# Two value projections as seven block products instead of eight, with the weight differences on GpSimd

**Profiler page.** One profiled execution on the slowest core, in us unless ns is written; L12 is line 12 of the kernel. 1 busy time (PEld: TensorE's weight loads), 2 busy tenths in 40 slices (PEclk: granted clock), 3 DMA queues, 4 the chain that ended last, 5 costly groups with the idle time before them and its releaser, 6 DMA issues.

```text
span 1391.2 us, 17185 instructions
## 1 busy us (share of the span) xinstructions
PE 1270.6 (91%) x6328; PEld 784.6 (56%) x6328; DVE 812.6 (58%) x1694; ACT 436.0 (31%) x1065; POOL 652.6 (47%) x647
## 2 busy tenths in 40 slices
PE   9999999999999999999999999988787877887786
PEld 8887686648887686549655565633333333333232
DVE  0776377441566287352357774869988654444445
ACT  1533344111334334222234443333323232222223
POOL 0556667431646667432204455445444545445550
PEclk9999999999999999999999999999998989999999
DMA  9544335546444344647449999999999999999995
GB/s 373 214 167 167 136 119 216 203 160 222 157 167 183 122 160 175 247 147 269 164 174 415 421 372 421 410 422 421 421 420 422 420 422 420 421 421 421 421 420 244
DMA packets 54061, 406.77 MB, mean 292 GB/s; under 512 B 6213, under 2 KB 8666, under 8 KB 11610
## 3 DMA queue, kind: packets, MB, share of 16 engines
q0 software_dynamic: 37184, 268.45, 46.6%
q1 hardware_dynamic: 15706, 136.18, 25.5%
q10 hardware_dynamic: 1088, 1.05, 0.4%
HBM read 403.53 MB, written 1.07 MB: 291 GB/s over the span
## 4 chain that ended last, share of the span: by engine, by line
PE 35%; DMA 20%; DVE 8%; ACT 2%; issue 1%; POOL 0%; DVEq 0%; ACTq 0%; POOLq 0%
PE bank L1181 13%; DMA kM<-in_peer_uv,vM 8%; PE pj L746 7%; PE pj L782 5%; PE pj L1044 4%; PE pj L761 3%; DMA qM<-in_peer_uv,vM 3%; DMA b<-in_peer_uv,vM 2%; DMA yT<-in_peer_uv,vM 2%; DMA more_rows<-in_peer_uv,vM 2%; DMA ring<-in_peer_uv,vM 2%; DVE ring L2001 1%; DVE kM L2001 1%; ACT rope L1417 1%; PE bank L706 0%
## 5 line engine op out<-in xcount | busy, mean ns | idle before, releaser
L746 PE MATMUL pj<-xT,ring 128*128 128x256 f32 (+1 forms) x1568 | 318.4, 363 | 0.9 <-ACT hv L1351 0.4
L746 PEld LDWEIGHTS pj<-xT,ring 128*128 128x128 f32 x1568 | 276.6, 190 | 36.5 <-issue 2.6
L642 POOL TENSOR_SCALAR more_rows<-more_rows,lbt 128x256 f32<-128x256 f32 x168 | 175.7, 1046 | 16.4
L681 POOL DMA_INDIRECT ring<-in_peer_uv,vM x100 | 114.1, 1141 | 123.8 <-PE bank L1181 110.3
L2001 DVE SCALAR_TENSOR_TENSOR ring<-ring,memT 128x1024 f32<-128x1024 f32 x101 | 122.2, 1225 | 76.8 <-DMA ring<-in_peer_uv,vM 72.6
L1415 ACT ACTIVATE rope<-vM 128x1 f32<-128x1 f32 (+2 forms) x112 | 22.6, 202 | 382.0 <-DVE ring L2001 146.8
L782 PE MATMUL pj<-ring,yT 128*128 128x512 f32 x320 | 140.8, 594 | 0.0
L640 POOL TENSOR_SCALAR mod_part<-more_rows,lbt 128x256 f32<-128x256 f32 x24 | 23.8, 991 | 246.0 <-issue 121.0
L643 POOL TENSOR_TENSOR mod_part<-mod_part,more_rows 128x256 f32<-128x256 f32 x168 | 127.1, 756 | 14.0
L1181 PE MATMUL bank<-ring,tri 128*128 128x512 f32 x212 | 103.1, 631 | 24.0 <-ACT tri L1423 20.2
L1181 PE MATMUL bank<-ring,causal 128*128 128x512 f32 x188 | 90.3, 625 | 11.0 <-ACT causal L1423 11.0
(11 more groups left out here) (399 smaller groups left out, 2093.0 us busy)
## 6 DMA issues: line engine op xcount, KB each, us to landing
ring<-in_units SPq DMA_DIRECT2D x42, 2048.0 KB, 9.5
more_rows<-in_w_ada SPq DMA_DIRECT2D x24, 1024.0 KB, 4.9
ring<-in_units SPq DMA_DIRECT2D x2, 1536.0 KB, 7.7
home<-in_units SPq DMA_DIRECT2D x1, 2048.0 KB, 14.3
ring<-in_peer_uv,vM POOLq DMA_INDIRECT x100, 26.7
memT<-in_mem SPq DMA_DIRECT2D x2, 512.0 KB, 5.4
ring<-in_units SPq DMA_DIRECT2D x1, 1024.0 KB, 9.2
xT<-in_x_turned SPq DMA_DIRECT2D x1, 1024.0 KB, 11.1
```

Of the source, the lines that this page charges most:

```text
L642: do(g.tensor_scalar(mod_w[:, c, :], mod_w[:, c, :], silu_c[:, c:c + 1], None, ALU.mult))
L681: pool.indirect_dma_start(row_slot[k], None, d["peer_uv_2"], bass.IndirectOffsetOnAxis(ap=expert[:, t, j:j + 1], axis=0))\
L746: ins = nc.tensor.matmul(pj[s][0:n, 2 * m + first:2 * m + stop], ring[:, slot, at:at + n], act[:, c, first:stop], start=(c == 0), stop=(c ...
```

**Starting point.**

| | us |
|---|---|
| time, median of 3 (lowest to highest) | 1395.18 (1393.79 to 1396.90) |
| profiled execution | 1393.01 |
| its span | 1391.2 |
| TensorE busy, whole span | 1270.6 (91%) |
| TensorE busy, 120 to 180 us | 59.11 of 60 |
| TensorE busy, 180 to 240 us | 60.00 of 60 |
| TensorE busy, 420 to 480 us | 59.20 of 60 |
| GpSimd busy, 120 to 180 us | 40.83 of 60 |
| VectorE busy, 120 to 180 us | 28.21 of 60 |

**Reference program.**

```python
h = x @ w_in[l]                       # 256 x 1024 times 1024 x 5536
(hg_q, hg_f, hg_i, hg_gate, mla_cq, mla_ckv, mla_kr, mla_gate,
 mem_q, mem_gate) = jnp.split(h, IN_OFFSETS, axis=-1)
y_hg = _hgrn2_group(hg_q, hg_f, hg_i, lower_bounds[l], hgrn_out_norm[l])   # value = hg_i
...
mod = jnp.einsum('bd,de->be', jax.nn.silu(c), w_ada[l]) + b_ada[l]         # of the last block
```

**Change tried.** Both value units are now one product of 256 x 1024 by 1024 x 1024, cut into 2 x 2 blocks and computed with seven block products (Winograd's form of Strassen's scheme). GpSimd makes four sums of blocks of `xT` ahead of modulation piece 2 of each layer, three differences of weight blocks ahead of piece 4 and a fourth ahead of piece 5, the weights in place in the ring and in steps of 512 columns. TensorE runs the products in the order J3 J1, J5 J2, J6 J7, J4. The results are put together by VectorE with seven adds (JC, JU, JV, JW) and one copy by ScalarE (JA). I1 and I0 are now loaded one behind the other; MV comes where I1 was; some `LD` and `AD` tasks stand later in the order.

```diff
-            P1 L05 Y1 LD AD I0a P2 LD L06 LD S4 S5 P3 I0b Y2 AD Y3 AD P4 MV Y4 L07 P5 G0a L08 LD Y5 LD AD G0b MQ LD
-            AD HO0 S6 HO1 HN0 L11 GEa AD P6 S7 GEb S8 HN1 L12 LD I1 Y6 L13 P7 P8 S9 L14 Y7 G1a G1b P9 Y8 AD L15 LD L16
+            P1 L05 Y1 LD AD J3 J1 P2 LD L06 LD S4 S5 P3 J5 J2 Y2 AD Y3 P4 J6 J7 Y4 L07 P5 J4 G0a L08 Y5 AD G0b MQ LD LD AD HO0 S6 HO1 HN0 L11 GEa LD AD P6 S7 GEb S8 HN1 L12 MV LD AD Y6 L13 P7 P8 S9 L14 Y7 G1a G1b P9 Y8 AD L15 LD L16
...
-    Db04 Y0 L04 P1 Db05 Da07 S3 Db06 Y1 AD L05 P2 P3 L06 S4 P4 S5 Y2 AD P5 Db07 Y3 Da08 AD Y4 Db08 L07 Y5 L08
+    Db04 Y0 L04 P1 Db05 Da07 S3 Db06 Y1 AD L05 P2 P3 L06 S4 P4 S5 JC Y2 AD P5 Db07 Y3 Da08 JU JV Y4 Db08 L07 JW Y5 L08
...
+            def sums_of_blocks(l):
+
+                x11, x12, x21, x22 = x_blocks()
+                s1, s2, s3, s4 = [sums_of_x[:, k, :, :] for k in range(4)]
...
+                do(g.tensor_tensor(s1, x21, x22, ALU.add))
+                do(g.tensor_tensor(s2, s1, x11, ALU.subtract))
+                do(g.tensor_tensor(s3, x11, x21, ALU.subtract))
+                do(g.tensor_tensor(s4, x12, s2, ALU.subtract), "x_sums")
+
+            def in_chunks(dst, first, second, done):
+
+                for c in range(DC // 2):
+                    do(g.tensor_tensor(dst[:, c, :], first[:, c, :], second[:, c, :], ALU.subtract),
+                       done if c == DC // 2 - 1 else None)
+
+            def sums_of_values(l, last):
+
+                w11, w12, w21, w22 = value_blocks(l)
+                if last:
+                    pool.wait_ge(sem("j_product2"), l + 1)
+                    in_chunks(w21, w21, w22, "j_weights4")
+                    return
+                for name in ("I1", "I0"):
+                    n = UNIT[l, name]
+                    pool.wait_ge(sem(f"ring_load{n % RING}"), ring_loads(n))
+                in_chunks(w12, w12, w11, "j_weights1")
+                pool.wait_ge(sem("j_product3"), l + 1)
+                in_chunks(w22, w22, w12, "j_weights2")
+                pool.wait_ge(sem("j_product1"), l + 1)
+                in_chunks(w11, w22, w11, "j_weights3")
...
             for j in range(N_MOD_PIECES):
+                l, piece = j // (N_MOD_PIECES // DEPTH), j % (N_MOD_PIECES // DEPTH)
+                if piece == 2:
+                    sums_of_blocks(l)
+                if piece == 4:
+                    sums_of_values(l, False)
+                if piece == 5:
+                    sums_of_values(l, True)
                 pool.wait_ge(sem("mod_load"), 16 * (j + 1))
...
+            def values_product(l, task):
...
+                a0, a1, b0, b1 = [pj[s][:, half * COLS:(half + 1) * COLS] for s in (1, 0) for half in range(2)]
+                k = int(task[1])
+                if k == 3:
+                    loaded(l, "I1")
+                    pe.wait_ge(sem("pj_free1"), BIG[l, "J"][1])
+                    pe.wait_ge(sem("x_sums"), l + 1)
+                elif k == 1:
+                    loaded(l, "I0")
+                elif k == 5:
+                    pe.wait_ge(sem("pj_free0"), BIG[l, "J"][0])
+                    pe.wait_ge(sem("j_weights1"), l + 1)
+                elif k == 6:
+                    pe.wait_ge(sem("j_weights2"), l + 1)
+                    pe.wait_ge(sem("j_copied1"), l + 1)
+                elif k == 7:
+                    pe.wait_ge(sem("j_weights3"), l + 1)
+                    pe.wait_ge(sem("j_seen2"), l + 1)
+                elif k == 4:
+                    pe.wait_ge(sem("j_weights4"), l + 1)
+                    pe.wait_ge(sem("j_seen6"), l + 1)
+                    pe.sem_inc(sem("unit_done"), 1)
+                rows, w, dst = {3: (s4, w22, a1), 1: (x11, w11, a0), 5: (s1, w12, b0), 2: (x12, w21, b1),
+                                6: (s2, w22, a0), 7: (s3, w11, b1), 4: (x22, w21, a0)}[k]
+                for c in range(DC // 2):
+                    ins = nc.tensor.matmul(dst, rows[:, c, :], w[:, c, :], start=(c == 0), stop=(c == DC // 2 - 1))
...
-                    elif task in ("I0", "I1"):
-                        q = int(task[1])
-                        unit_done(act, l, task)
-                        do(a.copy(hv[:, :, q * COLS:(q + 1) * COLS], pj[s][:, :].rearrange("p (a n) -> p a n", a=TT)),
-                           *freed(l, task))
-                        act.sem_inc(sem("hv_ready"), 1)
+                    elif task == "JA":
+                        act.wait_ge(sem("j_product1"), l + 1)
+                        do(a.copy(hv[:, 1, COLS:], pj[1][:, 0:COLS]), "j_copied1")
...
+                        if task == "JC":
+                            dve.wait_ge(sem("j_copied1"), l + 1)
+                            dve.wait_ge(sem("j_product2"), l + 1)
+                            do(v.tensor_tensor(c11, c22, pj[0][:, COLS:], ALU.add), "j_seen2")
+                        elif task == "JU":
+                            dve.wait_ge(sem("j_product6"), l + 1)
+                            do(v.tensor_tensor(c21, c22, pj[1][:, 0:COLS], ALU.add), "j_seen6")
+                            do(v.tensor_tensor(c12, c21, pj[0][:, 0:COLS], ALU.add))
+                        elif task == "JV":
+                            dve.wait_ge(sem("j_product7"), l + 1)
+                            do(v.tensor_tensor(c22, c12, pj[0][:, COLS:], ALU.add))
+                            do(v.tensor_tensor(c21, c21, pj[0][:, COLS:], ALU.add), "pj_free0", BIG[l, "J"][0] + 1)
+                            do(v.tensor_tensor(c12, c12, pj[1][:, COLS:], ALU.add))
+                        else:
+                            unit_done(dve, l, "I0")
+                            do(v.tensor_tensor(c21, c21, pj[1][:, 0:COLS], ALU.add), "pj_free1", BIG[l, "J"][1] + 1)
+                            dve.sem_inc(sem("hv_ready"), 2)
```

More of the change, by code:

```diff
@@ L73 @@
 ACT_HEAD = ["MK", "X MK"]
-ACT_ORDER = """C VEC N FP0 Q0 UQ KR UK UV Le01 S0 Le02 S1 Le03 P0 GM S2 Le04 Le05 P1 S3 Le06 P2 P3 S4 Q1 Le07 S5 P4 MV
-    I0 Le08 P5 FP1 G0 Le11 Le12 MQ HO0 S6 HN0 HO1 Le13 S7 P6 Le14 S8 GE HN1 P7 P8 I1 Le15 S9 Le16 P9 Le17 G1
+ACT_ORDER = """C VEC N FP0 Q0 UQ KR UK UV Le01 S0 Le02 S1 Le03 P0 GM S2 Le04 Le05 P1 S3 Le06 JA P2 Q1 P3 S4 Le07 S5 P4
+    Le08 P5 FP1 G0 Le11 Le12 MQ HO0 S6 HN0 HO1 Le13 S7 P6 Le14 S8 GE HN1 MV P7 P8 Le15 S9 Le16 P9 Le17 G1
     Le18 HO2 HN2 HO3 HN3 LN"""
@@ L81 @@
 DVE_ORDER = """F0 N FP0 R0 R1 R2 R3 Da01 KR Da02 S0 Db01 P0 Db02 L01 S1 Da03 L02 AD Db03 Da04 F1 AD S2 Da05 L03 Da06
-    Db04 Y0 L04 P1 Db05 Da07 S3 Db06 Y1 AD L05 P2 P3 L06 S4 P4 S5 Y2 AD P5 Db07 Y3 Da08 AD Y4 Db08 L07 Y5 L08
-    FP1 Da11 Da12 AD Db11 AD HO0 S6 L11 P6 HO1 HN0 Da13 Db12 Db13 S7 AD Da14 S8 P7 P8 HN1 Db14 L12 Y6 L13
+    Db04 Y0 L04 P1 Db05 Da07 S3 Db06 Y1 AD L05 P2 P3 L06 S4 P4 S5 JC Y2 AD P5 Db07 Y3 Da08 JU JV Y4 Db08 L07 JW Y5 L08
+    FP1 Da11 Da12 AD Db11 AD HO0 S6 L11 P6 HO1 HN0 Da13 Db12 Db13 S7 AD Da14 S8 P7 P8 HN1 Db14 L12 AD Y6 L13
     Da15 Da16 S9 Da17 P9 Y7 Db15 Db16 L14 Y8 AD L15 L16 Db17 L17 Da18 Db18 L18 Y9 HO2 AD HO3 HN2 AD HN3 AD LN"""
@@ L116, in unit_of @@
 def unit_of(task):
+    if task in ("J3", "J1"):
+        return {"J3": "I1", "J1": "I0"}[task]
     known = task[:2] in ONE_SLOT or output_unit(task[:2])
@@ L167, in big_uses @@
             turn = 0
+        elif name == "I1":
+            out[l, "J"] = tuple(uses)
+            uses = [uses[0] + 1, uses[1] + 1]
+            turn = 0
+        elif name == "I0":
+            pass
         elif name in ONE_SLOT or name == "C":
@@ L338, in build @@
         home = sb("home", [P, DC * COLS])
-        level_mask = home[:, 0:7 * P // 4].bitcast(u8).rearrange("p (m t) -> p m t", m=7)
+        sums_of_x = home[:, 0:16 * P].rearrange("p (k c t) -> p k c t", k=4, c=4)
+        level_mask = home[:, 16 * P:16 * P + 7 * P // 4].bitcast(u8).rearrange("p (m t) -> p m t", m=7)
         causal = sb("causal", [P, TT, T])
@@ L491, in up_weights, with value_blocks, x_blocks @@
                     w[:, UQ_W + 512:UQ_W + 1024])
+        def value_blocks(l):
+            return [ring[:, UNIT[l, name] % RING, :].rearrange("p (c n) -> p c n", c=DC)[:, half:half + DC // 2, :]
+                    for half in (0, DC // 2) for name in ("I0", "I1")]
+        def x_blocks():
+            return [xT[:, half:half + DC // 2, t * P:(t + 1) * P] for t in range(TT) for half in (0, DC // 2)]
         def ring_loads(n):
@@ L632, in _ @@
             do = steps(pool, "pool_step")
+            def sums_of_blocks(l):
+                x11, x12, x21, x22 = x_blocks()
+                s1, s2, s3, s4 = [sums_of_x[:, k, :, :] for k in range(4)]
+                if l:
+                    after(pool, "xT_ready", l - 1, 3)
+                    unit_done(pool, l - 1, "I0")
+                else:
+                    pool.wait_ge(sem("xT_load"), 16)
+                do(g.tensor_tensor(s1, x21, x22, ALU.add))
[20 more added lines that the diff above has]
+                in_chunks(w11, w22, w11, "j_weights3")
             pool.wait_ge(sem("silu_c"), 1)
             for j in range(N_MOD_PIECES):
```

(24 more changed lines are left out.)

**Outcome.** Change in run time: +3.1%.

| | before | after |
|---|---|---|
| time, median (lowest to highest) | 1395.61 (1393.79 to 1396.90) | 1438.85 (1437.40 to 1441.49) |
| ratio (95% interval) | | 1.0313 (1.0294 to 1.0332) |
| profiled execution | 1393.01 | 1441.49 |
| its span | 1391.2 | 1439.7 |
| TensorE busy, whole span | 1270.6 | 1281.0 |

The change is 43 us slower. The forecast was 1426 us with 1402 to 1444. Nearly all of the loss is made in the two layers: the first matmuls of the last block that use all of its input begin at 626.76 us before and at 673.40 us after, 46.6 us later, against 48.5 us between the two spans. In layer 0 the next layer's first matmuls begin at 315.60 us before and 338.86 us after, 23.3 us later; layer 1 adds the same again.

A forecast was written before the change was run, and what follows sets the result against it. TensorE was taken to bound both layers up to 600 us. Saved products (7 us in all) against GpSimd waits and late loads gave a net loss of 14 to 17 us per layer, 31 in all: 1426 us, range 1402 to 1444.

The forecast's parts named there:

- What is saved: Value units on TensorE: eight block products become seven, 3.5 us less per layer, 7 us in all.
- the scheme's vector adds: Adds that the change brings to each layer: they run on an engine with idle time; no size given.
- The chain to the seventh product: GpSimd, layer 0: 1.25 us per subtract, twelve take 15 us; seventh product starts near 168 us, TensorE waits 11 or more.
- The held load: Layer 0: modulation piece 3's load queues behind the second value unit's, held for a ring slot; costs some 7 us.
- The rest of the layer: After the products: GpSimd runs 20 to 29 us late; weight loads queued behind its pieces cost another 5 to 8 us.
- equal work is left: From the next unit, starting near 172 us in layer 0: work unchanged, as the memory values only change places.
- The sum: Whole kernel: net loss of 14 to 17 us per layer, 31 us in all, giving 1426 us.
- The way to the other side: Both layers: faster GpSimd subtracts and no held load leave about 1 us of waits per layer, 1390 us; chance faster 0.09.

The follow-up runs named there:

- the kernel with both edits: The changed kernel with the fourth weight difference straight behind the first three and modulation piece 3's load ahead of the second value unit's: 1426.64 us, ratio 1.0210.

**Why the prediction was right, and which of its terms were too small.**

The main cause of the measured outcome, 43 us more, is that GpSimd got too much to do in the wrong place. It already had a nearly full chain of modulation pieces (12 per layer; each is a load of 1 MB, some 14.5 us of arithmetic and a sum by TensorE), and it got 22.3 us of weight subtracts more per layer, in the middle of that chain and behind loads that the new order holds up. The chain then sets TensorE's pace in two ways: directly, by the wait ahead of the seventh product (13.3 us in layer 0, 12.1 us in layer 1), and later, by the weight units for TensorE that queue behind its loads and by its last sum. The proof is a cross of two edits, each kernel against the kernel before on the same chip. The changed kernel, 1438.85 us, loses 43.2 us. With the product waits for GpSimd taken away (fourth difference and one load moved ahead) it takes 1426.64 us and loses 29.0; with GpSimd's arithmetic from piece 5 on left out it takes 1429.55 us and loses 34.8; with both it takes 1397.72 us and loses 3.0. One edit alone gives 14.2 us, the other alone 8.4 us, both together 40.3 us, since what one wait gives back the other takes.

Step by step:

- **What is saved.** The prediction took 3.5 us per layer for the block product left out. Right: six of the seven took 3.5 us each in layer 0, and TensorE waited for none of the scheme's vector adds. The third product waited 2.8 us for its weight difference, where 1 to 2 us were forecast; that cost nothing more, as the seventh waited for GpSimd anyway.
- **The chain to the seventh product.** It took one 512-column subtract at 1.25 us; the median was 1.27 us. The Trainium skill, GPSIMD Engine Reference, section "Elementwise — side-by-side cycle accounting", gives about 2.6 cycles per element for such an operation; at the page's 1.2 GHz that is an estimate of 1.11 us before the fixed cost; the trace's median is 0.16 us above it. But twelve in a row took 17.06 us, 1.42 us apiece, not 15, and the seventh product started at 171.8 us, not 168: its wait was 13.3 us, not 11.
- **The held load.** The prediction said that the second value unit takes a ring slot that comes free late, that the load of modulation piece 3 queues behind it, and that this costs 7 us. Right: piece 3 started at 118.8 us in place of 111.3. The size was a choice, as the two landing times that it was taken from (9.5 and 4.9 us) give 5.5 us if the longer alone counts and 10.4 if they follow one another. With that load put ahead of the unit's the piece started at 111.4 us, and the kernel took 1429.31 us, a loss of 31.7 us in place of 43.2.
- **TensorE's clock, missing from the sum.** Behind its 13.3 us of idle time the seventh product took 6.05 us in place of 3.6; from 172 to 178 us the granted clock was 0.61, mostly the lower level of 1.2 GHz. That is 2.4 us in layer 0 and 2.8 us in layer 1, and the output units behind the wait for the last modulation sum lost 1.7 us more (22.56 us for 48 matmul records, against 20.87 us before; granted clock 0.93 from 316 to 339 us). The next unit started 14.8 us later than before, where the prediction had 9.
- **The rest of the layer.** It gave 5 to 8 us for weight loads queued behind late pieces. The layer's end moved by 8.5 us beyond that 14.8. So the size was met, but in part by luck. In the changed kernel only 1.2 us of wait for a load and 1.8 us for the last sum belong to this mechanism; 1.7 us are the clock. Another 3.0 us are waits for ScalarE, which the prediction put at nothing when it said that equal work is left. One of them, 1.0 us, is for the memory values, now made right ahead of their use; the other, 2.0 us, is for a PSUM area that the first output unit now finds occupied. With the fourth difference early, the wait for a load grew to 5.7 us, and the kernel still took 1431.92 us. That is where the mechanism shows: 12 us given back at the products were 5.4 us at the layer's end.
- **The sum.** 14 to 17 us per layer were forecast, 31 us in all; it was 23.3 us per layer in the profiled execution and 43 us in all between the medians. The direction, the place and the main mechanism were as told. The terms were too small by the clock, by 2 us of subtracts, and by the reordered work.
- **The way to the other side.** It said that with fast subtracts and no held load only 1 us of waits would remain per layer, at 1390 us. No run gave that: with no weight differences at all, and the load still held, the kernel took 1406.94 us, a loss of 9.3 us, and with no wait for GpSimd or a load left it took 1397.72 us, a loss of 3.0 us. There 4.8 us of waits for VectorE, 1.9 us for ScalarE's copy of the memory values and 4.1 us ahead of the first output unit are more than the 7 us saved. The last of these follows from the kernel's text: the block products shift the turn of the two PSUM areas, and the output unit now waits for ScalarE to empty one. No run tested it alone.

**What to carry to other kernels.**

Before work is moved to an engine that is "47% busy", look at what ends its idle time, and where it lies. From piece 3 on this one idled for the 5 us of a load between pieces, and in layer 0 it had two longer waits for TensorE: 13.1 us ahead of piece 2 and 12.3 us ahead of piece 11. The four sums of token blocks, 5.4 us, were put into the first of these, and piece 2 started as early as before (91.4 us). The weight differences, 22.3 us, came behind it, where only the second was left, a slack of about 7 us. When an in-order producer feeds an in-order consumer, place each operand by the time at which the consumer reaches it, and follow what else stands in the queues behind it. A wait that is taken away has to be followed to the end of the stage: here 12 us at one product were 5 us there, because the same chain ended a later wait. And when a task takes a shared buffer out of turn, look at who gets which buffer behind it.

**What was not expected of the hardware.**

TensorE's granted clock fell behind waits far shorter than the 13.3 us, and not each time. Behind a wait of 2.77 us a product took 6.71 us in one kernel (granted clock 0.55 from 140 to 147 us, nearly all at 1.2 GHz), and behind one of 2.75 us it took 3.67 us in another (granted clock 1.00 from 140 to 144 us) and, in the second layer of that same kernel, behind 2.76 us, 5.21 us (0.72 from 473 to 479 us). In the kernel with both edits a gate unit's half took 9.91 us behind a wait of 5.45 us, where the kernel before took 7.17; the granted clock was 0.73 from 203 to 213 us. So the first of these waits cost as much again in the matmuls behind it (3.1 us), and that of 5.45 us half as much (2.7 us):

```profile
202.80 9.91 PE L804 MATMUL pj<-xT,ring 128*128 128x256 f32 x32 [5.45 <-DMA ring<-in_units]
```
